# 64 row steps ahead of the dense tiles of a hybrid expert stage, and each v tile two tiles behind its u tile

### What does this kernel compute?

```python
def chunk(hc):
    q = (hc @ w_query).reshape(PEER_CHUNK, PEER_HEADS, 2, D_KEY // 2)
    s = jnp.einsum('chpd,hpnd->chpn', q, sub_keys).astype(jnp.float32)
    s_top, i_top = lax.top_k(s, PEER_TOPK)
    cand = (s_top[:, :, 0, :, None] + s_top[:, :, 1, None, :]).reshape(PEER_CHUNK, PEER_HEADS, PEER_TOPK * PEER_TOPK)
    cand_id = (i_top[:, :, 0, :, None] * N_KEYS + i_top[:, :, 1, None, :]).reshape(PEER_CHUNK, PEER_HEADS, PEER_TOPK * PEER_TOPK)
    best, pos = lax.top_k(cand, PEER_TOPK)
    eid = jnp.take_along_axis(cand_id, pos, axis=-1)
    gate = jax.nn.softmax(best, axis=-1).astype(hc.dtype)
    u = jnp.take(u_tab, eid, axis=0)
    act = jax.nn.gelu(jnp.einsum('chkd,cd->chk', u, hc)) * gate
    v = jnp.take(v_tab, eid, axis=0)
    return jnp.einsum('chk,chkd->cd', act, v)
```

### What does the change do?

- 64 row steps run ahead of the dense tiles (5 before): 48 between the parts of the two routes, 16 in the build. The other 192 are spread over the 128 dense tiles.
- The v rows of these 64 steps are not added on DVE. ACT makes a diagonal matrix of the weights of each step (6 buffers in hT), and PE multiplies it with the gathered row of v into PSUM banks 6 and 7 (mix). DVE adds this sum to the first row that it adds itself.
- The ids and the build use PSUM banks 2 to 5 in place of 4 to 7.
- In make, the two passes for hotA (compare, then multiply, 128x1024 each) become 8 instructions of 128x128 that do both.
- The second tile of x is routed in dense tiles 2 to 32 (2 to 57 before).
- PE goes up(e), down(e-2), and SP requests the u tile e+2 ahead of the v tile e.

The diff without semaphore lists, and without a hunk that only renumbers a PSUM bank:

```diff
@@ -1266,7 +1266,9 @@
 
         NE, HALF = NKEY, NKEY // 2
         NB, NQ = S // TB, HALF // FIRSTS
-        IN_BUILD = 5
+        IN_ROUTES, IN_BUILD = 48, 16
+        EARLY_ROWS = IN_ROUTES + IN_BUILD
+        SLOTS = 16 + H1 + 3
         UNITS = 12
         ALL = 2 * COLS
         uslot = wring[:, 0, 0:3072].rearrange("p (s k n) -> p s k n", s=3, k=KD)
@@ -1276,29 +1278,38 @@
...
+        diag = [hT[:, i // 2, (i % 2) * P:(i % 2 + 1) * P] for i in range(6)]
         act_, ids, keyrow = hT[:, 0:3, 0:S], hT[:, 3:6, 0:S], hT[:, 6, 0:NKEY]
         wm = G[:].rearrange("p a b i t -> p (a b i t)").rearrange("p (s k n) -> p s k n", s=4, k=KD)
 
+        assert EARLY_ROWS % RING == 0 and EARLY_ROWS <= COLS - RING
+
+        def steps_at_slot(r):
+            return r * IN_ROUTES // (2 * SLOTS)
+
         def steps_at_build(b):
-            return b * IN_BUILD // NB
+            return IN_ROUTES + b * IN_BUILD // NB
 
         def steps_at(e):
-            return IN_BUILD + e * (ALL - IN_BUILD) // NE
+            return EARLY_ROWS + e * (ALL - EARLY_ROWS) // NE
+
+        def rows_weighed(steps):
+            return max(0, (steps - 1) // RING * RING)
         turn_after = next(e for e in range(NE) if steps_at(e + 1) > COLS + RING - 1)
 
-        L_AT, L_STEP, SUMS_AT, H_AT, TAIL_AT = 2, 2, 35, 36, 53
+        L_AT, SUMS_AT, H_AT, TAIL_AT = 2, 18, 19, 28
         PICKED = 9
         LISTED, ROUTED = 16 * 5, 16 * 5 + 2 + H1 * 5 + PICKED + 3
         EID = 2 * ROUTED + 16 * 5 + 2 + H1 * 5 + PICKED + 2
...
             away, back = (away0, away1), (back0, back1, back2, back3)
             us, vs = g[:RING], g[RING:]
@@ -1344,9 +1355,9 @@
                 for s in range(2):
                     sp.wait_ge(away[s].sem, 16 * NB // 2)
                 for e in range(NE):
-                    load_v(e)
                     if e + 2 < NE:
                         load_u(e + 2)
+                    load_v(e)
                     q, part = (e - 1) // FIRSTS - 1, (e - 1) % FIRSTS
                     if e >= 1 and 0 <= q < NQ and part < 4:
                         sp.wait_ge(weighted.sem, FIRSTS * (q + 1))
@@ -1385,8 +1396,19 @@
                         pe.wait_ge(hready.sem, 4)
                     pe.wait_ge(routed.sem, ROUTED * (j + 1))
                     for i, x in enumerate((esel[:, 0, :], esel[:, 1, :], gate[:, 2 + j, :])):
-                        m = nc.tensor.transpose(ps[:, 6 + j, i * P:(i + 1) * P], x, ident[:])
+                        m = nc.tensor.transpose(ps[:, 2 + j, i * P:(i + 1) * P], x, ident[:])
                     m.then_inc(idturned.sem, 1)
+
+                def mix(first, last):
+                    for n in range(first, last):
+                        if n == 0:
+                            pe.wait_ge(hready.sem, 4)
+                        pe.wait_ge(diagd.sem, n + 1)
+                        pe.wait_ge(vs[n % RING].sem, 16 * (n // RING + 1))
+                        for b in range(2):
+                            m = nc.tensor.matmul(ps[:, 6 + b, :], diag[n % 6], gv[:, n % RING, b * 512:(b + 1) * 512],
+                                                 start=n == 0, stop=n == EARLY_ROWS - 1)
+                        m.then_inc(mixed.sem, 1)
 
                 def build():
                     for b in range(NB):
@@ -1397,9 +1419,10 @@
                             pe.wait_ge(rowcopied.sem, UNITS)
                             pe.wait_ge(idcopied.sem, 2)
                         for i in range(TB):
-                            m = nc.tensor.matmul(ps[:, 4 + 2 * (b % 2) + i // 4, (i % 4) * NKEY:(i % 4 + 1) * NKEY], hotB[:, b % 2, i, :],
+                            m = nc.tensor.matmul(ps[:, 4 - 2 * (b % 2) + i // 4, (i % 4) * NKEY:(i % 4 + 1) * NKEY], hotB[:, b % 2, i, :],
                                                  hotA[:, b % 2, i, :], start=True, stop=True)
                         m.then_inc(gfull.sem, 1)
+                        mix(rows_weighed(steps_at_build(b)), rows_weighed(steps_at_build(b + 1)))
 
                 def up(e):
                     pe.wait_ge(utf[e % 3].sem, 16 * (e // 3 + 1))
@@ -1422,11 +1445,9 @@
                     m.then_inc(vdone.sem, 1)
 
                 def turn_acc(t):
-                    if t == 0:
-                        pe.wait_ge(gcopied.sem, 2 * NB)
-                    else:
+                    if t:
                         pe.wait_ge(added.sem, KD)
-                    pe.wait_ge(summed.sem, COLS * (t + 1))
+                    pe.wait_ge(summed.sem, COLS * (t + 1) - EARLY_ROWS)
                     for k in range(KD):
                         m = nc.tensor.transpose(ps[:, 6 + k // 4, (k % 4) * P:(k % 4 + 1) * P], acc[:, k * P:(k + 1) * P], ident[:])
                     m.then_inc(turned2.sem, 1)
@@ -1439,15 +1460,18 @@
                         columns(u - 1)
                     if u == 6:
                         turn_ids(0)
+                    mix(rows_weighed(steps_at_slot(2 * SLOTS * u // UNITS)), rows_weighed(steps_at_slot(2 * SLOTS * (u + 1) // UNITS)))
                 columns(UNITS - 1)
                 turn_ids(1)
                 build()
+                mix(EARLY_ROWS - RING, EARLY_ROWS)
                 for e in range(NE):
                     up(e)
-                    if e:
-                        down(e - 1)
-                    if e - 1 == turn_after:
+                    if e >= 2:
+                        down(e - 2)
+                    if e - 2 == turn_after:
                         turn_acc(0)
+                down(NE - 2)
                 down(NE - 1)
                 turn_acc(1)
 
@@ -1464,8 +1488,11 @@
                         ap=eid[:, n // COLS, n % COLS:n % COLS + 1], axis=0)).then_inc(us[n % RING].sem, 16)
 
                 def gather_v(n):
-                    if n >= RING:
-                        pool.wait_ge(summed.sem, n - RING + 1)
+                    if n >= RING + EARLY_ROWS:
+                        pool.wait_ge(summed.sem, n - RING - EARLY_ROWS + 1)
+                        pool.sem_inc(slots.sem, 1)
+                    elif n >= RING:
+                        pool.wait_ge(mixed.sem, n - RING + 1)
                         pool.sem_inc(slots.sem, 1)
                     nc.gpsimd.indirect_dma_start(gv[:, n % RING, :], None, vb, bass.IndirectOffsetOnAxis(
                         ap=eid[:, n // COLS, n % COLS:n % COLS + 1], axis=0)).then_inc(vs[n % RING].sem, 16)
@@ -1504,7 +1531,7 @@
 
                 def copy_ids(j):
                     act.wait_ge(idturned.sem, j + 1)
-                    nc.scalar.activation(ids[:, :, j * P:(j + 1) * P], ps[:, 6 + j, 0:3 * P].rearrange("p (i t) -> p i t", i=3),
+                    nc.scalar.activation(ids[:, :, j * P:(j + 1) * P], ps[:, 2 + j, 0:3 * P].rearrange("p (i t) -> p i t", i=3),
                                          ACT.Copy).then_inc(idcopied.sem, 1)
 
                 def copy_gates(b):
@@ -1524,8 +1551,17 @@
                         act.wait_ge(vdone.sem, e - 2)
                     nc.scalar.activation(act_[:, e % 3, :], ps[:, 4 + e % 2, 0:S], ACT.Gelu_apprx_tanh).then_inc(active.sem, 1)
 
+                def diagonals(q):
+                    act.wait_ge(weighed.sem, q + 1)
+                    for n in range(q * RING, (q + 1) * RING):
+                        if n >= 6:
+                            act.wait_ge(mixed.sem, n - 5)
+                        nc.scalar.activation(diag[n % 6], ident[:], ACT.Copy, scale=wgt[:, q % 2, n % RING:n % RING + 1]).then_inc(diagd.sem, 1)
+
                 def gelu_rows(first, last):
                     for n in range(first, last):
+                        if n % RING == 0 and RING <= n < EARLY_ROWS:
+                            diagonals(n // RING - 1)
                         if n % RING == RING - 1:
                             s = n // RING % 2
                             act.wait_ge(dotted.sem, n + 1)
@@ -1538,15 +1574,24 @@
                     if u:
                         copy_columns(u - 1)
                     if u == 6:
-                        exp_gate(2, 1)
                         copy_ids(0)
+                    first, last = (steps_at_slot(2 * SLOTS * x // UNITS) for x in (u, u + 1))
+                    if u % 6 == 5:
+                        shift_at = steps_at_slot(u // 6 * SLOTS + 16 + H1)
+                        gelu_rows(first, shift_at)
+                        exp_gate(2 + u // 6, 1 + u // 6)
+                        gelu_rows(shift_at, last)
+                    else:
+                        gelu_rows(first, last)
                 copy_columns(UNITS - 1)
-                exp_gate(3, 2)
                 copy_ids(1)
                 for b in range(NB):
                     copy_gates(b)
                     gelu_rows(steps_at_build(b), steps_at_build(b + 1))
+                diagonals(EARLY_ROWS // RING - 1)
                 for e in range(NE):
+                    if e == 0:
+                        act.wait_ge(mixed.sem, EARLY_ROWS)
                     gelu_all(e)
```

(56 more changed lines are left out.)

### What does the profiler show before the change?

The page is one execution under the profiler, slowest core; times in us unless marked ns, Lnnn a source line. Parts: engine busy times, 40 slices in busy tenths (PEclk is TensorE's granted clock), DMA queues, the critical chain, the costliest instruction groups (busy, mean ns, idle before and its releaser), DMA issues. The chain is left out here.

```text
span 4833.9 us, 44933 instructions
## 1 busy us (share of the span) xinstructions
PE 3764.7 (78%) x14778; PEld 2740.2 (57%) x14778; DVE 2513.5 (52%) x4845; ACT 600.1 (12%) x1598; POOL 1319.2 (27%) x1156
## 2 busy tenths in 40 slices
PE   7768996848998999967882444545999797998798
PEld 2344443247777787745771111214886686886587
DVE  0245326898878777754548878663534201333301
ACT  0232002021000000012210001101012101001200
POOL 0053000004555666623104777772000000000000
PEclk9878998889999999987995666767987899997699
DMA  6102421728999999950545999996841243752242
GB/s 233 46 7 85 128 67 68 279 64 317 415 416 397 399 416 416 415 209 24 182 146 218 367 380 368 409 399 242 306 148 47 105 156 114 260 183 81 87 148 96
DMA packets 512972, 1068.67 MB, mean 221 GB/s; under 512 B 28644, under 2 KB 282468, under 8 KB 512006
## 3 DMA queue, kind: packets, MB, share of 16 engines
q1 hardware_dynamic: 361192, 525.14, 30.5%
q0 software_dynamic: 147456, 536.94, 28.4%
q10 hardware_dynamic: 4128, 4.19, 0.3%
HBM read 1048.33 MB, written 17.83 MB: 221 GB/s over the span
## 5 line engine op out<-in xcount | busy, mean ns | idle before, releaser
L2138 PE MATMUL ps<-hT,wring 128*128 128x256 f32 x2816 | 621.9, 382 | 32.5 <-PEq L134 32.5
L1761 PE MATMUL ps<-gv,diag 128*128 128x512 f32 x512 | 299.7, 751 | 405.5 <-DMA gv<-in_v_tab,eid 299.7
L2138 PEld LDWEIGHTS ps<-hT,wring 128*128 128x128 f32 x2816 | 539.8, 192 | 108.8 <-issue 34.3
L1463 POOL DMA_INDIRECT gu<-in_u_tab,eid x256 | 303.5, 1185 | 935.8 <-DVE dots L1623 450.7
L1420 PE MATMUL ps<-hT,wring 128*128 128x256 f32 x2048 | 479.6, 388 | 65.0 <-DVE hT L1616 63.7
L1420 PEld LDWEIGHTS ps<-hT,wring 128*128 128x128 f32 x2048 | 387.2, 192 | 150.6 <-DVE hT L1616 98.1
L1411 PE MATMUL ps<-hT,wring 128*128 128x256 f32 x2048 | 463.7, 380 | 1.4 <-ACT G L1518 1.4
L1761 PEld LDWEIGHTS ps<-gv,diag 128*128 128x128 f32 x512 | 122.3, 247 | 581.3 <-issue 455.9
L1411 PEld LDWEIGHTS ps<-hT,wring 128*128 128x128 f32 x2048 | 389.7, 190 | 54.6 <-issue 1.6
L1867 DVE CUSTOM_DVE_ANT_0 junk<-gu,htok 128x1024 f32<-128x1024 f32 x256 | 313.7, 1225 | 142.0 <-DMA gu<-in_u_tab,eid 134.0
L1640 DVE SCALAR_TENSOR_TENSOR wring<-gv,wgt,wring 128x1024 f32<-128x1024 f32 x254 | 326.8, 1287 | 106.6 <-DMA gv<-in_v_tab,eid 99.6
(11 more groups left out here) (279 smaller groups left out, 4419.6 us busy)
## 6 DMA issues: line engine op xcount, KB each, us to landing
wring<-in_u_first SPq DMA_DIRECT2D x128, 512.0 KB, 9.0
wring<-in_v_tab SPq DMA_DIRECT2D x128, 512.0 KB, 6.7
lslot<-in_ada_w SPq DMA_DIRECT2D x32, 1536.0 KB, 10.8
wring<-in_ffn_w_gate SPq DMA_DIRECT2D x44, 1024.0 KB, 6.9
wring<-in_ffn_w_up SPq DMA_DIRECT2D x44, 1024.0 KB, 9.2
wring<-in_ffn_w_down SPq DMA_DIRECT2D x44, 1024.0 KB, 5.0
wring<-in_w_mod SPq DMA_DIRECT2D x12, 2048.0 KB, 7.6
wring<-in_w_in SPq DMA_DIRECT2D x48, 512.0 KB, 5.9
```

Source lines behind the costliest of these rows:

```text
L1463: nc.gpsimd.indirect_dma_start(gu[:, n % RING, :], None, ub, bass.IndirectOffsetOnAxis(ap=eid[:, n // COLS, n % COLS:n % COLS + 1], axis=0 ...
L1761: m = nc.tensor.matmul(ps[:, mixed_banks(t) + b, :], diag[:, s, i, :], gv[:, BYDVE + i, b * 512:(b + 1) * 512], start=first, stop=last)
L2138: m = nc.tensor.matmul(ps[:, 4 + 2 * s + n, q * S:(q + 1) * S], up_slot(s, q)[:, k, n * P:(n + 1) * P], hT[:, k, 0:S], start=k == 0, stop= ...
```

### How fast was the old version?

| | |
|---|---|
| time before, median of 3 runs | 4864.16 us (4858.04 to 4864.78) |
| profiled execution, its own time | 4835.69 us |
| its span in the trace | 4833.9 us |
| mean granted TensorE clock | 0.87 |
| PE busy | 3764.7 us (78%) |
| DVE busy | 2513.5 us (52%) |
| ACT, POOL busy | 600.1 us (12%), 1319.2 us (27%) |
| DMA | 1068.67 MB, mean 221 GB/s |

### What was predicted before the run?

The prediction took DMA, then PE, to bound the dense tiles, and DVE, then DMA, routing. Dense -90, routing +80, build -10 and hand-over +5 sum to -15 us: 4846 us, in 4815 to 4885.

### Did it help?

Change in run time: +0.90%.

The changed kernel takes 4906.72 us (median of 4 runs, 4893.96 to 4910.55) against 4861.1 us of the kernel before in the same comparison: ratio 1.0090, 95% interval 1.0069 to 1.0111. It is slower by 45.6 us; 4846 us in 4815 to 4885 was forecast.

What follows compares the result with a forecast made beforehand.

Steps and rivals of the forecast that it cites:

- The dense part would change from DMA to PE as its limit, and gain 90 us: Dense tiles: 59 row steps leave, DMA would need about 845 us, PE 880; 905 us taken, a gain of 90.
- the floor of 880 us: Dense tiles: PE's 4096 matmul instructions at the packed pace of 233 in 50 us take 880 us.
- The credit to the order of the tiles: Dense tiles: PE's 62 us of waits for DVE's hT mostly go, as each v tile comes a tile later.
- Routing would lose 80 us, as DMA would need 200 us in place of some 120: Routing: DMA moves 25 MB of w_mod in 69 us and 53 MB of rows and scores in about 130; 80 us lost.
- The build would gain 10 us: Build: the new make saves 22 us on 32 blocks, 11 more dots cost 15; about 10 us gained after adds and gaps.
- handing the last four early rows over to the dense tiles would cost 5: Before the first dense tile: passing the last four rows through ACT, DVE and PE costs 5 us.
- The strongest way to the other side: Dense tiles and routing: PE and DMA interfere, tiles keep 940 us, routing takes 215, about 4890 us; slower by over 0.2%: 0.28.

### Why was the prediction wrong?

The main cause of the slowdown: 48 row steps in the routing part cost 116.7 us there, and 59 fewer in the dense part bring only 97.3 us; the build adds 26.6, and the sum is 46.0 us in the traces, 45.6 in the times. The last 32 of the early rows decide it: they cost 90.1 us in routing and bring 27.7 us in the dense part. With 32 early rows in place of 64, nothing else changed, the kernel is faster than the old one by 28 us (ratio 0.9941), of which the traces show 18 in the hybrid stage. Part of routing's loss is a wait in one queue: moving the gelu of the rows ahead of the modulation copy in ACT's queue, with all work kept, makes routing 32.4 us shorter and takes the ratio from 1.0090 to 1.0015.

The forecast was 15 us faster, so it missed by 61 us: 37 in routing, 32 in the build and the hand-over, less 7 that the dense part gained beyond the forecast.

Point by point:

- **The dense part would change from DMA to PE as its limit, and gain 90 us: right.** It gained 97.3 us and ended at 889.7 us with PE busy 887; the floor of 880 us had been read from one packed stretch of 233 matmul instructions in 50 us.
- **The credit to the order of the tiles: wrong.** The prediction said that the 62 us of PE's waits for hT would go because each v tile comes a tile later. With v tiles one behind u tiles again and the 64 early rows kept, the dense part took 891.3 us in place of 889.7 and PE waited 3.7 us for hT. By the traces the waits had come from DVE standing at gathers while DMA was full (204 us before, 41.5 after), and went with the rows. What the order does with the rows left in was not run.
- **Routing would lose 80 us, as DMA would need 200 us in place of some 120: this step failed, by 37 us.** The busy times were forecast fairly: DVE was put at 66 us more, and 61 came; PE was put at 0.46 us for each of its instructions on a row, and a block of 16 took 7.13 us, 0.45 each. What was missing is a wait. A stretch lasts as long as its fullest resource only where the queues let the others run ahead. Here a chain goes around the in-order queues of DVE, ACT and PE: DVE's dots, ACT's gelu, DVE's weighing, ACT's diagonals, PE's mix (its product of the diagonals with the rows of v). ACT's queue held the gelu behind the copy of a modulation row, that is behind 7.0 us of PE's product and 1.05 us of its columns, and these behind the mix of the rows before. DVE stood 56.2 us for a gelu of 0.2 us. With the gelu first, this wait was 3.0 us and routing lost 84.3 us. Taking three quarters of PE's product away, with the order left as it was, gave nearly the same 31.1 us; taking away 16.8 MB of transfers gave only 10.0.
- **That 84.3 us come near the forecast 80 is in part luck.** The prediction took DMA's time before as some 120 us; by the trace DMA was busy for 0.60 of the 152.9 us, 92 us. By the 200 us of DMA alone, routing would have become only 47 us longer. With the gelu first DMA was busy for 0.92 of 237.2 us, 218 us. The prediction also read DVE as full before the dense tiles, 88 of 100 us; PE was busy 97 us of the same 100.
- **What the trace before could have told.** Its page shows no such wait, as no row step lay in routing. But the diff shows copy_row ahead of gelu_rows in ACT's loop, and the row for ACT's copy in the trace before shows an engine that mostly stood waiting for PE, 105.9 us in front of 12 copies:

```profile
L1494 ACT ACTIVATE rstd<-ps 2x512 f32<-2x512 f32 x12 | 7.0, 586 | 105.9 <-PE ps L1379 82.2 <-PE ps L1371 23.7
```

  Work placed behind such a wait gets it as latency. The Trainium skill, page "PSUM — Partial Sum Buffer", section "Engine vs sequencer instructions", says that ScalarE, VectorE and GpSimdE queues are strictly first in, first out; the trace agrees, with a gelu held from 968.8 to 980.7 us behind a copy.
- **The build would gain 10 us, and handing the last four early rows over to the dense tiles would cost 5: this step failed too, by 32 us; the two together lost 26.6.** The small instructions were taken at near 0.2 us each, from a form of 0.23 us (22 us saved stand for 0.22 each); eight took 2.13 us, 0.27 each. So the new make saved 7.1 us (measured with the old one put back) and not 22. The 11 more dots cost 14 us, as forecast. Not foreseen was that mix runs in blocks of 7.13 us on PE, behind which DVE waited 12.7 us in all for the build's matmuls (1.2 before). From the last build matmul to the first up 9.3 us passed, 1.7 before, mostly the last four rows' mix: 7.6 us more, where 5 were forecast. In all DVE's busy time in this part grew by 3.5 us and its idle time by 23.1. For all but the 7.1 us this rests on the traces; no run takes it apart.
- **The strongest way to the other side** was that PE and DMA interfere in both stretches, so that the dense part keeps 940 us, routing takes 215 and the time is 4890 us. The slowdown came, but not in that way: the dense part took 889.7 us, and routing 269.6.

The cause is shown by runs for 32 us of routing's loss and for what the rows bring. Of the 84 us that stay with the gelu first, 61 are DVE's extra work (191.6 against 130.8 us busy) and 23 its extra idle time; it waits 29 us there for gathers and scores at a DMA share of 0.92. How the two would divide with a deeper ring was not tried, nor were 32 early rows together with the gelu first.

### What carries over to other kernels?

When work moves from a stretch held by one resource into another, its gain ends where the next limit begins: read that floor first (here PE's 880 us) and move only as many steps as reach it, since the first 27 row steps brought 2.58 us each and the next 32 only 0.87, at a price in routing that rose from 1.7 to 2.8 us, of which about 1.0 was the wait for the gelu. Sums of busy time per engine tell a stretch's length only if no short link of a chain stands in an in-order queue behind a wait for another engine; so look in the diff at what stands ahead of each new instruction in its queue, and put short work that others wait for ahead of copies that nobody waits for. PE's waits for DVE in a stretch where DMA is full can be DMA's, passed on: here they went with the row steps, in the old order of tiles as in the new.

### What did the hardware show beyond this?

- The share of DMA time is not a measure of bytes: it was 1.01 at 407 GB/s in the dense part with 32 early rows, and 0.98 at 383 GB/s with 64, where 6% fewer bytes a second moved. The share of 0.98 did not mean that DMA held the stretch: PE had only 2.5 us of waits.
- Eight instructions of 128x128 on DVE lasted 0.35 us each in the mean but followed each other every 0.27 us (2.13 us for eight), while one pass of 128x1024 on two tensors took 1.22 us.
